# More buffers for x staging, the gating stage and the pool stage of a two-layer hybrid block

### What does this kernel compute?

```python
def reference(x, ...):                       # x: 8 x 2048 x 1024, two layers
    for i in range(DEPTH):
        h = rms_norm(x, norm1_w[i])
        pa, pb, pc, pd = jnp.split(h @ w_in[i], IN_SPLITS, axis=-1)
        ya = gmlp_mixer(pa, ...)             # gelu, norm of v, causal 128x128 mix per chunk, gate
        yb = ssd_mixer(pb, ...)              # depthwise conv, state-space scan by chunks
        yc = pool_mixer(pc, ...)             # below
        yd = diff_attn_mixer(pd, ...)        # differential attention with a distance bias
        x = x + concat(ya, yb, yc, yd) @ w_out[i]
        h = rms_norm(x, norm2_w[i])
        x = x + (silu(h @ ffn_w_gate[i]) * (h @ ffn_w_up[i])) @ ffn_w_down[i]
    return x

def pool_mixer(h, w, scale):                 # 4 groups of 64 columns, windows 2, 4, 8, 16
    ...
        window_sum = cs_g[:, 1:] - jnp.take(cs_g, lo, axis=1)
        outs.append(window_sum / count - hf[:, :, g])
    y = jnp.einsum('blgd,gde->blge', jnp.stack(outs, axis=2), w) * scale
```

### What was edited?

Staging of x gets four buffers and semaphores where it had two. Stage A's buffers are taken by t modulo 3. Stage C has a buffer of projected input for each half, and projects both halves ahead of VectorE's work on the first. Three small loads on GpSimd's queue get semaphores of their own.

```diff
-        stage = [bm.alloc([128, D], F32) for _ in range(2)]
+        stage = [bm.alloc([128, D], F32) for _ in range(4)]
...
-            st = stage[t % 2]
-            P.dma('sp', st, x_d[t * 128:(t + 1) * 128, :], 'xin%d' % (t % 2), writes_sb=[st])
+            st = stage[t % 4]
+            P.dma('sp', st, x_d[t * 128:(t + 1) * 128, :], 'xin%d' % (t % 4), writes_sb=[st])
...
-        gA = [bm.alloc([128, 512], F32) for _ in range(2)]
-        gB = [bm.alloc([128, 512], F32) for _ in range(2)]
...
+        NBA = 3
+        gA = [bm.alloc([128, 512], F32) for _ in range(NBA)]
+        gB = [bm.alloc([128, 512], F32) for _ in range(NBA)]
...
-        P.dma('pool', wsTm, wsT_d[li].rearrange("h s t -> s h t"), 'misc', writes_sb=[wsTm])
+        P.dma('pool', wsTm, wsT_d[li].rearrange("h s t -> s h t"), 'wsT', writes_sb=[wsTm])
...
-            par = t % 2
+            par = t % NBA
...
-        pcx = bm.alloc([128, 16 + L], F32)
+        pcxs = [bm.alloc([128, 16 + L], F32) for _ in range(2)]
...
-                P.dma('pool', dst, poolw_d[li][2 * cc + gg], 'misc', writes_sb=[dst])
-        P.memset('pool', pcx[:, 0:16], 0.0)
+                P.dma('pool', dst, poolw_d[li][2 * cc + gg], 'wbd', writes_sb=[dst])
+        P.memset('pool', pcxs[0][:, 0:16], 0.0)
+        P.memset('pool', pcxs[1][:, 0:16], 0.0)
...
         for cc in range(2):
             for s in range(NS):
                 b = psbank()
                 proj_fm(pC, cc * 128, s, b)
-                P.copy('act', pcx[:, 16 + s * 512:16 + (s + 1) * 512], psA[:, b, :])
+                P.copy('act', pcxs[cc][:, 16 + s * 512:16 + (s + 1) * 512], psA[:, b, :])
+        for cc in range(2):
+            pcx = pcxs[cc]
...
-        P.dma('pool', wdt, win_piece(1536, 4), 'misc', writes_sb=[wdt])
+        P.dma('pool', wdt, win_piece(1536, 4), 'wdt', writes_sb=[wdt])
```

More of the change, by code:

```diff
@@ L511, in layer @@
         wsTm = bm.alloc([128, 4, 128], BF16)
-        gA = [bm.alloc([128, 512], F32) for _ in range(2)]
-        gB = [bm.alloc([128, 512], F32) for _ in range(2)]
[L514 to L517, removed]
-        P.dma('pool', wsTm, wsT_d[li].rearrange("h s t -> s h t"), 'misc', writes_sb=[wsTm])
+        NBA = 3
+        gA = [bm.alloc([128, 512], F32) for _ in range(NBA)]
+        gB = [bm.alloc([128, 512], F32) for _ in range(NBA)]
+        vnb = [bm.alloc([128, 256], BF16) for _ in range(NBA)]
+        yab = [bm.alloc([128, 256], BF16) for _ in range(NBA)]
+        ssv = [bm.alloc([128, 4], F32) for _ in range(NBA)]
+        rsv = [bm.alloc([128, 4], F32) for _ in range(NBA)]
+        P.dma('pool', wsTm, wsT_d[li].rearrange("h s t -> s h t"), 'wsT', writes_sb=[wsTm])
         P.tt('dve', wsTm, wsTm, Ub[:].unsqueeze(1).to_broadcast([128, 4, 128]), ALU.mult)
```

### Where does the old version spend its time?

One profiled execution on the slowest core, in us unless ns is written; L12 is line 12 of the kernel. 1 busy time (PEld: TensorE's weight loads), 2 busy tenths in 40 slices (PEclk: granted clock), 3 DMA queues, 4 the chain that ended last, 5 costly groups with the idle time before them and its releaser, 6 DMA issues.

```text
span 2692.7 us, 26256 instructions; the slowest of 8 cores (2685.1 to 2692.7 us)
## 1 busy us (share of the span) xinstructions
PE 2151.7 (80%) x9828; PEld 944.6 (35%) x9828; DVE 989.2 (37%) x1912; ACT 874.4 (32%) x1512; POOL 285.5 (11%) x428
## 2 busy tenths in 40 slices
PE   4556755878878999999965486478778799999997
PEld 3222343433323344444312233343323334444443
DVE  2542055321114443334455403642221344333445
ACT  2322344546661211111142233454567231111111
POOL 0340032010000000000005102301110000000000
PEclk6677966878889999999977698696888899999999
DMA  6011010200000632301200201011000062213103
GB/s 145 16 17 16 1 24 1 32 0 1 0 1 1 99 47 33 47 16 24 26 0 1 32 0 24 1 16 16 1 1 0 1 94 32 38 26 48 24 1 125
DMA packets 56655, 69.19 MB, mean 26 GB/s; under 512 B 5456, under 2 KB 46416, under 8 KB 56528
## 3 DMA queue, kind: packets, MB, share of 16 engines
q0 software_dynamic: 51200, 49.63, 13.0%
q1 hardware_dynamic: 5328, 17.88, 2.1%
HBM read 108.75 MB, written 8.39 MB: 44 GB/s over the span
## 4 chain that ended last, share of the span: by engine, by line
PE 70%; DVE 13%; ACT 8%; POOL 4%; issue 3%; DMA 2%; ACTq 0%; DVEq 0%; POOLq 0%; SPq 0%
PE psA L197 63%; ACT s_arena L212 6%; DVE s_arena L215 5%; PE psA L201 3%; DVE s_arena L225 3%; POOL s_arena L215 3%; PE pst L201 2%; PE pst L197 2%; ACT s_arena L230 1%; DMA s_arena<-x 1%; POOL s_small L215 1%; DVE s_xT L215 1%; DVE s_hT L225 1%; DVE s_small L237 0%; DVE s_small L221 0%
## 5 line engine op out<-in xcount | busy, mean ns | idle before, releaser
L197 PE MATMUL psA<-s_hT,s_arena 128*128 128x512 bf16 x3712 | 844.4, 386 | 2.8 <-ACT s_arena L212 2.8
L197 PE MATMUL psA<-s_arena 128*128 128x512 bf16 (+3 forms) x1662 | 411.8, 367 | 268.9 <-POOL s_arena L215 126.4
L197 PEld LDWEIGHTS psA<-s_hT,s_arena 128*128 128x128 bf16 x3712 | 368.6, 99 | 453.2 <-issue 29.4
L212 ACT ACTIVATE s_arena<-psA 128x512 bf16<-128x512 f32 (+1 forms) x354 | 210.2, 594 | 951.8 <-PE psA L197 892.5
L197 PE MATMUL psA<-s_mixT,s_arena 128*128 128x512 bf16 x1920 | 450.5, 385 | 13.4 <-DVE s_xT L215 12.7
L215 DVE TENSOR_TENSOR s_xT<-s_xT,psA 128x512 f32<-128x512 f32 x448 | 303.9, 687 | 120.3 <-PE psA L197 114.2
L197 PEld LDWEIGHTS psA<-s_arena 128*128 128x128 bf16 (+1 forms) x1662 | 129.4, 112 | 535.5 <-ACT s_arena L212 188.4
L215 DVE TENSOR_TENSOR s_mixT<-s_arena,psA 128x512 bf16<-128x512 bf16 x176 | 121.0, 688 | 478.5 <-PE psA L197 475.7
L197 PEld LDWEIGHTS psA<-s_mixT,s_arena 128*128 128x128 bf16 x1920 | 166.0, 99 | 287.8 <-DVE s_xT L215 125.0
L212 ACT ACTIVATE s_arena<-psA,s_cF 128x512 bf16<-128x512 f32 x352 | 229.5, 692 | 54.2 <-PE psA L197 53.4
L215 POOL TENSOR_TENSOR s_arena<-s_arena 128x256 f32<-128x256 f32 (+2 forms) x160 | 119.1, 745 | 778.3 <-DVE s_arena L215 700.2
(11 more groups left out here) (82 smaller groups left out, 1271.4 us busy)
## 6 DMA issues: line engine op xcount, KB each, us to landing
s_arena<-ffn_w_gate POOLq DMA_DIRECT2D x10, 1024.0 KB, 12.3
s_arena<-ffn_w_up POOLq DMA_DIRECT2D x10, 1024.0 KB, 15.6
s_arena<-ffn_w_down POOLq DMA_DIRECT2D x10, 1024.0 KB, 9.5
s_arena<-x SPq DMA_DIRECT2D x16, 512.0 KB, 4.4
s_arena<-w_in POOLq DMA_DIRECT2D x8, 1024.0 KB, 10.6
out<-s_arena SPq DMA_DIRECT2D x16, 512.0 KB, 2.7
s_arena<-w_out POOLq DMA_DIRECT2D x4, 1024.0 KB, 9.6
s_arena<-w_in POOLq DMA_DIRECT2D x4, 512.0 KB, 12.1
```

Of the source, the lines that this page charges most:

```text
L197: return self.op('pe', lambda e: e.matmul(out, lhsT, rhs, start=start, stop=stop, **kw), reads=[lhsT, rhs], writes=[out])
L212: return self.op('act', lambda e: e.activation(out, in_, func, **kw), reads=rd, writes=[out])
```

### What were the times without the change?

| | |
|---|---|
| median of 3 runs | 2693.52 us (2693.22 to 2695.2) |
| the profiled execution's own time | 2694.54 us |
| its span (slowest core; all cores) | 2692.7 us (2685.1 to 2692.7) |
| TensorE busy | 2151.7 us (80%) |
| VectorE busy | 989.2 us (37%) |
| ScalarE busy | 874.4 us (32%) |
| GpSimd busy | 285.5 us (11%) |
| chain that ended last | TensorE 70%, VectorE 13%, ScalarE 8%, GpSimd 4%, DMA 2% |

### What did the forecast say?

TensorE was taken to bound the kernel over most of its span, but mostly to wait where the change acts. Pool stage 21.3, loading x 6.8 and gating 3 us sum to 31.1 us saved: 2662.4 us, range 2651 to 2675.

### Did it help?

The kernel now needs 1.4% less time.

The changed kernel took 2656.74 us (median of 9 runs) against 2695.0 us of the kernel before in the same comparison (median of 10 runs): 38.3 us less. Their ratio is 0.9858, interval 0.9845 to 0.9872. The time lies inside the range on record, 5 us under its point.

A forecast was written before the change was run, and what follows sets the result against it.

The forecast's parts named there:

- The prediction had 21.3 us: Pool stage: projecting the second half beneath VectorE's first half saves about 10.9 us in layer one, 10.4 us in layer two.
- VectorE's second half stayed exposed: Pool stage: VectorE's work on the second half, some 14 us, would not be hidden.
- the load term: Loading x with four tiles outstanding: 6.8 us saved, 4 us before the first norm and about 2.8 us at later slabs.
- Ahead of the first slab's norm: Loading x: x arrives at a rate shared with weight loads; four tiles outstanding were estimated to save 4 us.
- the norms of the second and third slab: Loading x: later slabs wait 3.35 and 1.35 us for their last tile; about 2.8 us of this is won.
- That these periods would stop at VectorE: Loading x, later slabs: PSUM banks come free only after VectorE's norm work, limiting the gain to about 2.8 us.
- The gating term: Gating stage, third buffer: 1.5 us saved in each layer, 3 us; TensorE's 3.67 us wait for GpSimd sets the period.
- The way in which it could have ended slower: After the pool stage: bunched projections leave TensorE at the lower clock, costing 20 us a layer or more; slower 0.02.
- The three predicted terms: Pool stage 21.3 us, loading x 6.8 us and gating stage 3 us, in sum 31.1 us saved.

### Why was the prediction right, and where a step missed?

The main cause of the 38 us is the order of the pool stage, 21.4 us; the four staging buffers of x gave 10.4 us, and the third gating buffer about 1. TensorE used to hold the projections of the second half of the channels behind small matmuls that waited for VectorE; with all projections ahead of them, they run beneath VectorE's first half. The stage went from 47.0 to 36.3 us in the first layer and from 46.7 to 35.9 us in the second. The prediction had 21.3 us, read as the distance from the end of VectorE's first half to the start of its second. With the pool stage changed alone it took 36.1 and 35.8 us; with the second copy of the input but the old order 46.9 and 47.6 us. Between these two kernels only the order differs, and their shortest runs took 2665.0 and 2688.3 us. So the buffer only permits the gain, and the order makes it. VectorE's second half stayed exposed, as predicted: TensorE waits 12.70 us for it in the kernel after (core 3), 15.61 before.

The step that missed is the size of the load term, 6.8 us predicted for four staging buffers of x. It measured 10.4 us between the medians of the cores, and 11.6 us on core 5 in both traces (last norm matmul at 86.15 and 74.51 us). Its two parts:

- Ahead of the first slab's norm the prediction estimated 4 us, with nothing more behind it than that x comes in at a rate shared with the weight loads. This part was mis-sized: it was 8.1 us (41.6 to 33.4). Most of it does not need the weights: with the weight loads held back in both, two buffers had the first norm matmul at 33.5 us and four at 27.4 us, so the two further buffers are worth 6 us there. Beside the weights they also take a larger share of the DMA engines: from 12 to 17 us, while TensorE works off the first two tiles, the x queue of core 5 moved 0.18 MB with two buffers and 0.86 MB with four, and from 12 to 37 us 3.4 and 4.9 MB. The 1024 KB weight load lands after 24.9 us where it took 17.0. The Trainium skill says, in "DMA: Bandwidth & Descriptors", section "Queues, rings and completion order", that each DMA engine takes turns between the queue rows that have work. The trace agrees: from 12 to 17 us, with work in both queues, they had 54.4% and 53.6% of the engines' time, and with one of them nearly empty 103.7% and 11.6%.
- For the norms of the second and third slab it had 2.8 us. Between the medians this part was 2.3 us, so the size held; on core 5, whose waits the estimate was read from, the periods went from 18.07 to 15.23 and from 16.68 to 15.16 us, 4.4 us. That these periods would stop at VectorE was right: TensorE's last wait there is 2.10 us for VectorE's copies out of PSUM, which stand behind the norm in VectorE's order.

The gating term was small, as predicted, and still too large: 3 us predicted, 1.2 us between before and after, 0.4 us with that part alone. The wait of 2.73 us for a buffer at every second tile looked like a cost and was none. The third buffer removed it, and the wait for VectorE one instruction later grew from 0.89 to 1.94 us. The period of two tiles, set by the path from projection to mixing matmul through ScalarE, VectorE and GpSimd, was 10.87 us before (134.87 to 145.74 us on the profiled core) and 11.07 us with the third buffer alone.

The way in which it could have ended slower, a lower clock behind the pool stage, did not occur: from there to the first score matmul of attention it took 279.3 us in the first layer where it had 280.5, and 281.9 us in the second where it had 281.6.

The small terms that nobody predicted are the attention of the first layer, 298.7 to 295.9 us, and 1.2 us between the pool stage and it. They are not work saved by the change: in the kernel before itself two cores took 295.5 us for this attention at a granted clock of 0.82 and the other six 298.7 us at 0.80 or 0.81, with the same matmuls. With the second copy and the old order, which won nothing in its own stage, it took 295.2 us, and with four x buffers alone 298.4 us. What leads a core to one time or the other is not shown.

Sum as measured by stages: 21.4 + 10.4 + 1.2 + 2.8 + 1.2 - 1.6 = 35.4 us, against 36.0 us between the slowest cores of the two traces and 34.0 us between the medians of their cores. The three predicted terms measured 33.0 us for 31.1: the load term, too small by 3.6 us, and the gating term, too large by 1.8 us, partly cancel, and that much of the nearness is luck. The 4.0 us in and ahead of the attention come on top and were no part of the forecast.

### What carries over to other kernels?

Look for an in-order engine that has an instruction waiting for another engine ahead of work that is already free to run: the gain of moving that work up is the distance between the two pieces of the waiting engine, and a second buffer is only the permit. A deeper load queue can win more than the waits that the trace shows at single loads: here 8 us ahead of the first norm, 6 of them also with no other queue at work. Where another queue competes, ask which transfer is needed first; holding the weights back won another 5.5 to 6.9 us in the load phase here. A buffer wait counts only if nothing else releases the next instruction at about the same time; look one instruction further on each engine before it is summed up. And compare a stage across the cores of one kernel before a difference of 3 us is put down to a change.

### What did the runs show of the hardware?

TensorE's clock was granted at a third level. In the run with the pool stage alone, the convolution stage of the second layer ran on cores 0 and 1 with a granted clock of 0.81 from 1520 to 1615 us, alike in each part of it, while core 4 had 1.00. Eight 512-column matmuls took 2.27 us there and 1.89 us on core 4. The timelines of TensorE, core 0 and then core 4:

```profile
1543.34 2.27 PE L197 MATMUL psA<-s_hT,s_arena 128*128 128x512 bf16 x8
```

```profile
1542.76 1.89 PE L197 MATMUL psA<-s_hT,s_arena 128*128 128x512 bf16 x8
```

2.27 / 1.89 is 1.20, near 1 / 0.81 = 1.23. Shortly before, TensorE had waited 12.63 us for VectorE on core 0 and 12.63 us on core 4 too, so this wait does not tell them apart. The stage took 126.4 us on core 0 instead of 110.6 (109.8 on core 4). It was seen on cores 0, 1, 4 and 5 of the kernel with two copies and the old order as well (about 125.2 us, clock 0.81), and in both layers on cores 0 and 1 of the kernel with two x buffers and late weights (128.2 and 125.5 us), where the granted clock was 0.81 as well from 240 to 300 us. A stage that is 15 us longer on some cores is more than the parts under test were worth, and the time is that of the slowest core; so it may be why the kernel before spread by 26 us on the first of the two other chips. No trace of the kernel before was taken there, but its runs fit: in the one of 2718.7 us cores 0 and 1 took 2716.8 and 2716.1 us at mean clocks of 0.862 and 0.861, and cores 6 and 7 2685.9 and 2687.3 us at 0.873 and 0.875.

The Trainium skill names this level in "TensorE: Matmul & The Clock Gate", section "Seeing it yourself": a peak-current limit that takes a whole die to 13/16 of the clock, 81.2%. The trace agrees in the level, 0.81. It does not agree in the extent: in the run with the pool stage alone cores 2 and 3, of the same die as 0 and 1, had 1.00 or the lower of the two usual levels, 0.5, throughout, and took 110.6 and 109.8 us for the stage; there the measurement decides. In the kernels before and after no core shows this level at all, not even in the feed-forward, where core 5 of the kernel before had 1.00 from 900 to 1350 us with TensorE busy for 445 of the 450 us. What brings a pair of cores to this level stays open.
